# Five offsets within a line of 512 bytes for five pairs of split weight buffers

### What does this kernel compute?

```python
def recurrent_mixer(h, w_in, conv_w, conv_b, w_r, b_r, w_i, b_i, lam, w_out):
    proj = h @ w_in.astype(h.dtype)
    xb, gate = proj[..., :LRU_WIDTH], proj[..., LRU_WIDTH:]
    xb = causal_depthwise_conv(xb, conv_w, conv_b)
    y = rg_lru(xb, w_r, b_r, w_i, b_i, lam)
    return (y * jax.nn.silu(gate)) @ w_out.astype(h.dtype)

def attention_mixer(h, w_in, w_out, cos, sin):
    proj = h @ w_in.astype(h.dtype)
    q, k, v, gate = jnp.split(proj, 4, axis=-1)
    ...
    o = moba_attention(q, k, heads(v))
    ...
    return (o * jax.nn.silu(gate)) @ w_out.astype(h.dtype)
```

### Which lines change?

Buffers of 8, 8, 16 and 32 words that nothing uses are allocated ahead of the second, third, fourth and fifth pair, and each `whi` is now followed by its `wlo` in place of all `whi` ahead of all `wlo`. Counted from a line of 512 bytes, the five pairs start at 0, 32, 64, 128 and 256 bytes; before, all started at 0. The four `raw` buffers stay where they were. All that stands behind the pairs, from `xt` on, moves up by 256 bytes. No instruction is added or taken away, and no size, order or wait is changed.

```diff
+STAGGER = (0, 8, 8, 16, 32)
+
...
         raw = [sb(f"raw{j}", CHUNK) for j in range(NRAW)]
-        whi = [sb(f"whi{j}", CHUNK, F32R) for j in range(NSPLIT)]
-        wlo = [sb(f"wlo{j}", CHUNK, F32R) for j in range(NSPLIT)]
+
+        whi, wlo = [], []
+        for j, words in enumerate(STAGGER):
+            if words:
+                sb(f"gap{j}", words)
+            whi.append(sb(f"whi{j}", CHUNK, F32R))
+            wlo.append(sb(f"wlo{j}", CHUNK, F32R))
         xt = sb("xt", KT * T)
```

### What does the profiler show before the change?

The page is one execution under the profiler, slowest core; times in us unless marked ns, Lnnn a source line. Parts: engine busy times, 40 slices in busy tenths (PEclk is TensorE's granted clock), DMA queues, the critical chain, the costliest instruction groups (busy, mean ns, idle before and its releaser), DMA issues.

```text
span 228.3 us, 3992 instructions
## 1 busy us (share of the span) xinstructions
PE 220.8 (97%) x1616; PEld 208.8 (91%) x1616; DVE 167.8 (73%) x232; ACT 137.8 (60%) x214; POOL 14.4 (6%) x38
## 2 busy tenths in 40 slices
PE   7999989999999999999999999999999999999990
PEld 2799989999999999999999999998999999998880
DVE  2687996897978999768668799769444969557533
ACT  4692997998994995704485734836008651176344
POOL 4388000000000000000000000000000000000000
PEclk9999999999999999999999999999999999999997
DMA  5999857740564280029946437580820460000004
GB/s 138 361 416 426 336 223 300 284 175 3 184 197 174 33 337 0 0 82 376 388 171 195 175 116 264 188 327 29 278 92 0 132 238 0 3 0 0 3 0 184
DMA packets 7937, 38.96 MB, mean 171 GB/s; under 512 B 1008, under 2 KB 1136, under 8 KB 4208
## 3 DMA queue, kind: packets, MB, share of 16 engines
q1 hardware_dynamic: 7776, 38.67, 45.6%
q10 hardware_dynamic: 144, 0.05, 0.1%
HBM read 37.66 MB, written 1.05 MB: 170 GB/s over the span
## 4 chain that ended last, share of the span: by engine, by line
PE 80%; DVE 10%; ACT 5%; issue 3%; POOL 0%; DVEq 0%; ACTq 0%; POOLq 0%
PE work L272 62%; PE acc L272 17%; DVE wlo L770 2%; DVE xc L820 2%; PE work L441 1%; DVE hh L854 1%; ACT sq L599 1%; DVE gs L832 1%; DVE xt L1016 1%; DVE hh L848 1%; ACT whi L529 1%; PE acc L421 1%; ACT xt L760 1%; DVE gs L803 1%; ACT L537 1%
## 5 line engine op out<-in xcount | busy, mean ns | idle before, releaser
L272 PE MATMUL work<-hhi,whi 128*128 128x256 f32 x304 | 88.5, 291 | 0.6 <-DVE wlo L770 0.6
L272 PE MATMUL work<-hlo,whi 128*128 128x256 f32 x304 | 85.9, 283 | 0.0
L272 PE MATMUL work<-hhi,wlo 128*128 128x256 f32 x304 | 85.9, 283 | 0.0
L770 DVE TENSOR_TENSOR wlo<-raw,whi 128x2048 fp32r<-128x2048 f32 (+2 forms) x35 | 70.8, 2043 | 5.0 <-ACT whi L529 4.3
L529 ACT ACTIVATE whi<-raw 128x2048 fp32r<-128x2048 f32 (+2 forms) x35 | 58.9, 1708 | 3.9 <-DMA raw<-w 3.8
L272 PEld LDWEIGHTS work<-hhi,whi 128*128 128x128 f32 x304 | 58.2, 191 | 1.3 <-issue 1.0
L272 PEld LDWEIGHTS work<-hlo,whi 128*128 128x128 f32 x304 | 58.2, 192 | 0.3
L272 PEld LDWEIGHTS work<-hhi,wlo 128*128 128x128 f32 x304 | 58.2, 191 | 0.0
L688 ACT ACTIVATE ix<-work,rtok 128x256 f32<-128x256 f32 x8 | 3.4, 471 | 31.0 <-PE work L272 31.0
L272 PE MATMUL acc<-yhi,whi 128*128 128x256 f32 x64 | 18.1, 283 | 0.4 <-DVE wlo L770 0.4
L272 PE MATMUL work<-whi,hhi 128*128 128x256 f32 x64 | 18.2, 284 | 0.0
(11 more groups left out here) (115 smaller groups left out, 335.1 us busy)
## 6 DMA issues: line engine op xcount, KB each, us to landing
raw<-w SPq DMA_DIRECT2D x29, 1024.0 KB, 5.5
raw<-w SPq DMA_DIRECT2D x8, 256.0 KB, 6.6
rr<-w_r SPq DMA_DIRECT2D x4, 512.0 KB, 6.1
xt<-x_t SPq DMA_DIRECT2D x4, 256.0 KB, 6.3
raw<-w SPq DMA_DIRECT2D x2, 512.0 KB, 7.6
out_t<-xt SPq DMA_DIRECT2D x4, 256.0 KB, 2.2
sq<-g_last SPq DMA_DIRECT2D x1, 512.0 KB, 4.1
tab<-tables SPq DMA_DIRECT2D x1, 320.0 KB, 6.5
```

Source lines behind the costliest of these rows:

```text
L272: return pe.matmul(o, w_, x_, start=start, stop=stop, skip_group_check=True)
L770: tt(wlo[s][:, piece(n, c)], raw[n % NRAW][:, piece(n, c)], f(whi[s])[:, piece(n, c)], ALU.subtract)\
```

### How long did it take before?

| what | before |
|---|---|
| time, median of 3 (lowest to highest) | 230.29 us (230.13 to 230.30) |
| the profiled execution's own time | 230.07 us |
| its span in the trace | 228.3 us |
| mean granted clock of TensorE | 0.993 |
| TensorE busy | 220.8 us, 97% of the span |
| VectorE busy | 167.8 us, 73% |
| ScalarE busy | 137.8 us, 60% |
| DMA | 38.96 MB, 171 GB/s |

### What was expected?

The prediction took TensorE to bound the kernel: 230.29 us before, plus 0 for TensorE, 0 for the splits and 0 for the buffers from xt on, gave 230.3 us, range 229.8 to 230.9.

### What happened to the run time?

Change in run time: -0.72%.

The changed kernel takes 228.70 us (median of 8 runs, 228.13 to 229.55) against 230.31 us (8 runs, 230.13 to 231.39). The ratio is 0.9928 with a 95% interval of 0.9903 to 0.9953, so it is faster by 0.7%. The profiled execution took 228.43 us with a span of 226.6 us, 1.7 us less than before.

A forecast was written before the change was run, and what follows sets the result against it.

The forecast's parts named there:

- TensorE bounds the kernel; only the pace of an engine can change: Whole kernel: TensorE is busy for 97% of the span; only operands' places within 512-byte lines could change time, through engine pace.
- ScalarE's and VectorE's splits don't change: Splits on both engines: ScalarE's steady 0.83 ns a word shows no stalls to remove, VectorE taken as the same; plus 0.
- The slower way: Splits in the chain, 7.44 us: writes 32 or 64 bytes past a line add 0.7 us, giving 231.0 us; slower 0.12.
- TensorE's pace doesn't follow the offset: plus 0: TensorE's products: 0.121 us each streaming yhi and ylo, taken as off a line, against 0.123 for hhi and hlo; plus 0.
- New beginnings of the buffers from xt on touch short pieces alone: plus 0: Buffers from xt on: their new starting places affect only short pieces of work, so they were given 0 us.
- The weights' place is one step more removed, as their load overlaps the products: Weight loads on TensorE: they overlap the products, so the weights' place matters less directly; no size of its own.

The follow-up runs named there:

- the second run: Products alone, with fewer stationary columns, wider products and rows behind a short product; distance 64 gave 117.8 ns in both sections, 113.3 late in two rows.

### Why was the prediction wrong?

The forecast was 230.3 us, no change, within 229.8 to 230.9; the changed kernel took 228.70 us.

**TensorE bounds the kernel; only the pace of an engine can change.** That held. The program's instructions and waits are the same, and the gain is in pace: from first to last start in each chunk of weights the products took 1.69 us less in all, and the span fell by 1.7 us.

**ScalarE's and VectorE's splits don't change.** That held: 58.9 and 70.8 us busy before and after. The slower way, splits held up by writes 32 or 64 bytes past a line, didn't happen.

**TensorE's pace doesn't follow the offset: plus 0.** This is the step that failed: the term was -1.7 us in place of 0. The paces meant here are the mean distances in time from one product's start to the next. The step failed in two ways. The comparison looked at the place of one operand, the moving one, on a line or off it. What counts is the distance in bytes between the moving and the stationary operand. Moving both by 64 bytes left the time where it was (230.17 us, ratio 0.9991); moving the activations alone by 192 bytes, with every weight buffer at its old place, gave 227.08 us (0.9864). The comparison also had the places the wrong way round: all buffers begin 128 bytes past a line, so before the change yhi stood on a line and hhi 128 bytes past one. And the rows compared, 0.121 against 0.123 us for each product, mixed other forms into the second, 16 of its 208. Product by product the paces were 118.6 and 119.8 ns, a difference of 1% between distance 128 and distance 0, and 1% of the products' time is over 2 us. It was read as nothing.

**New beginnings of the buffers from xt on touch short pieces alone: plus 0.** The reason doesn't hold, as hhi, hlo, yhi and ylo, which most products stream, stand behind xt and move with it. The term came out near 0 by luck of the amount: with all behind the pairs moved by 256 bytes and the pairs at one place the kernel took 229.96 us, while a move of 192 bytes took off 3.2 us.

**The weights' place is one step more removed, as their load overlaps the products.** They do overlap: in the trace a load lasts 0.19 us and the products start 0.12 us apart. But the overlap is where the cost comes from. In a kernel of products alone, those with 128 stationary columns ran at 119.8 ns at distance 0 and at 113.3 or 117.8 at distance 64; with 64 or 32 columns they ran at 113.3 at both. That the load of the next weights and the stream of the current product hold each other up is the reading of these numbers; which part of the memory or of TensorE they share isn't shown.

The main cause of the 0.7% is thus that three of the five pairs no longer stand at a distance of 0, counted within 256 bytes, from hhi and hlo, at which products of 128x128 by 128x256 are 119.8 ns apart. The third pair, 320 bytes away, ran at 113.4 to 115.3 ns where it was stationary against hhi and hlo, and gave 0.97 of the 1.69 us; the second and fourth, at 118.3 and 118.7, gave 0.47 and 0.21; the first and the fifth, at 256 and 0 bytes, gave almost nothing. With the third pair alone at its distance the kernel took 229.32 us against 230.18. With the new order and the move of xt but all pairs at one place it took 229.96 us (ratio 0.9983, 0.9964 to 1.0002, no difference that can be told).

The Trainium skill, "SBUF — State Buffer", section "SBUF: two separate sides", says that TensorE never waits on another engine's access. These runs agree: the paces in a kernel with nothing but products were those of the whole kernel, 119.8 ns at distance 0 in both. The section "A bandwidth-pool intuition that's wrong" of the same page gives TensorE a second, independent read port for the weights. Here the two reads weren't independent in time, 113.3 against 119.8 ns by their distance, and the measurement decides.

What stays open: what sets which of the two paces a row takes at distances of 64 or 192, counted within 256 bytes. Products alone took 113.3 in one run at distance 64 and 117.8 in another, after other sections, and both within the second run. One and the same chunk (K0, third pair) at 320 bytes ran at 115.3 in the changed kernel and at 117.8 with the third pair alone at its distance. The changed kernel's runs spread over 1.4 us (228.13 to 229.55), but those of the kernel before spread over 1.3 (230.13 to 231.39), so the spread tells nothing of it.

### What carries over to other kernels?

Where float32r products with fresh weights each time bound a kernel, compare start-to-start distances, not durations, between chunks whose operands stand at different distances, and try one gap between weights and activations before anything larger. Here 48 words, 192 bytes in each partition, gave twice the gain of the five offsets (227.08 us). The best of the distances tried depends on the product's width (64 bytes for 256 columns, 0 for 512), so measure it for each form. With that gap an estimated 4.5 us in products became 3.2 us of time, as work of VectorE and ScalarE came onto the chain; look for the next engine in line before counting on the sum.

### What did the runs show of the hardware that was not expected?

- Products of float32r 128x128 by 128x256 ran at 113.3, 117.8, 118.3 to 118.8, 119.8 or 120.1 ns from start to start, by the distance between their operands, and no run came under 113.3. In the same runs bfloat16 products of that shape (of zeros), at the end of the warm-up, were 109.3 ns apart.
- One distance can have two steady paces, 113.3 and 117.8 ns, and in one run a single product of 96 columns ahead of a row was enough to change from 117.8 to 113.3.
- With 512 columns the order turns round: 227 ns at distance 0, 233 at 64, 232 at 128. In the changed kernel one chunk of the second layer's output product (P1), whose distance went from 384 to 0, ran at 228.8 ns against 232.1 before.
- Stationary operands of 64 and 32 columns cost the same as each other, and distance made no difference to them (113.3 ns).
